# Convolution slabs by AND of 32-bit words, a regroup in longer pieces, and new turn tables

## The diff under test

1. **Slabs.** `same` becomes a mask of 32-bit integers (-1 on the diagonal, else 0), and a slab is the AND of the mask with the taps, read as 32-bit words that hold two taps each. An instruction covers 9 x 32 x 2 words of 4 bytes where it covered 36 x 32 elements of 2 bytes. The columns of a slab are now in the order (channel, offset) instead of (offset, channel), and `cvo` puts them right as it reads PSUM (every fourth column).
2. **Regroup.** `ustage` now has 136 columns for each of the 4 phases and 4 blocks, the blocks next to each other, and U likewise. One transfer moves 32 partitions x 1088 bytes (4 blocks x 136 columns x 2 bytes): 32 pieces. The 8 leading columns are put into the staging area by a DVE copy before the transfer (`ush`), and the last 8 are kept for the next group by another (`ust`). The halo writes its columns to `uH` and has no transfers of its own; group 0's regroup is sent after the halo's `ga`.
3. **Queues.** POOL loads the taps and conv cache, then the cached values, then three weight blocks (two memory K, one memory V), then waits for group 0's regroup and loads both key caches. `same` is loaded by SP. `ANT` of a group's last tile waits for the regroup, since its columns now overlap the staging area; `usp` waits for the last `cv` of the group before.
4. **Turn tables.** All four are replaced (not shown). On PE the first `cv` of each group now stands further ahead. Steps between the last `ga` that feeds it and the first `cv`, before and after: group 0 (from the halo's `ga`): ga4 x4, eb4, uo4, q4 x4, one transposition, k-1 x4, k4 x4, kt4, v-1 x4; now ga4 x4, eb4, uo4. Group 1: 15 S, 6 up0, 4 up4, a PV and a transposition; now 7 S, 4 up0, 2 up4. Group 2: q x4, k x4, v x4, a dn0, a dn4, an S; now q x4, k x3. Group 3: q x4, k x4, kt x4, v, uo, 2 dn1; now q x4, k x4, kt x3, uo, a dn1. On DVE the first two slabs of group 0 stand at about the same place as before, and the third right behind the sample's `u32`, ahead of the memory rows' `na`. The memory K/V steps begin after the same halo steps as before and stand more evenly among the attention steps.

```
@@ in_proj: order of the steps
-        if g >= 1 and g != SAMPLE:
+        if g in (1, 2, 3):
             steps += [("ush", g)]
...
-        if g != SAMPLE:
+        if g in (1, 2):
+            steps += [("ust", g)]
+        if g == HALO:
+            steps += [("ush", 0), ("ust", 0), ("usp", 0)]
+        if g in (1, 2, 3):
             steps += [("usp", g)]
@@ tiles
-        uH = sbf[1][:, 128:256].rearrange("p (o i a) -> p o i a", o=4, i=4)
+        uH = u32[:].rearrange("p a b -> p (a b)").bitcast(BF16)[:, 0:128].rearrange("p (i o a) -> p i o a", i=4, o=4)
-        ustage = lambda g: uH if g == HALO else mixT[:, 4:8, :].rearrange("p o (i a) -> p o i a", i=4)
-        U4 = U[:].rearrange("p (o c) a -> p o c a", o=4)
+        ustage = mix_flat[:, 1920:4096].rearrange("p (i o a) -> p i o a", i=4, o=4)
+        U4 = U[:].rearrange("p (c o) a -> p c (o a)", c=4)
@@ DVE
             def ush(g):
-                dve.wait_ge(*at("cv_mm", g - 1, NCG - 1))
-                copy(out=U[:, :, 0:8], in_=U[:, :, 128:136]).then_inc(*up("ush", g))
+                if g == 0:
+                    dve.wait_ge(*at("u", HALO, 3))
+                else:
+                    dve.wait_ge(*at("ut", g - 1))
+                    dve.wait_ge(*at("wo2_ps", g - 1, 3))
+                copy(out=ustage[:, :, :, 0:8], in_=uH).then_inc(*up("ush", g))
+
+            def ust(g):
+                dve.wait_ge(*at("u", g, 3))
+                dve.wait_ge(*at("ush", g))
+                copy(out=uH, in_=ustage[:, :, :, 128:136]).then_inc(*up("ut", g))
...
-                tt(out=slab[n % 2][:].rearrange("p d (o c) -> p (d o) c", o=4),
-                   in0=same[:].unsqueeze(1).to_broadcast([128, 4 * NSHIFT, 32]),
-                   in1=wph[:, cg, :].unsqueeze(2).to_broadcast([128, 4 * NSHIFT, 32]),
-                   op=ALU.mult).then_inc(*up("slab", g, cg))
+                tt(out=slab[n % 2][:].bitcast(I32).rearrange("p d (c h) -> p d c h", h=2),
+                   in0=same[:].unsqueeze(1).unsqueeze(3).to_broadcast([128, NSHIFT, 32, 2]),
+                   in1=wph[:, cg, :].bitcast(I32).rearrange("p (d h) -> p d h", h=2).unsqueeze(2).to_broadcast(
+                       [128, NSHIFT, 32, 2]), op=ALU.bitwise_and).then_inc(*up("slab", g, cg))
...
-                out = conv_rows(g)[:, :, oc * 128:(oc + 1) * 128].rearrange("p o (g c) -> p g o c", g=4)
-                bias = bdwb[:, oc * 128:(oc + 1) * 128].rearrange("p (g c) -> p g c", g=4)
-                tt(out=out, in0=PA.of["cv", g, oc].rearrange("p (g o c) -> p g o c", g=4, o=4),
-                   in1=bias.unsqueeze(2).to_broadcast([128, 4, 4, 32]), op=ALU.add).then_inc(*up("cv", g, oc))
+                tt(out=conv_rows(g)[:, :, oc * 128:(oc + 1) * 128],
+                   in0=PA.of["cv", g, oc].rearrange("p (c o) -> p o c", o=4),
+                   in1=bdwb[:, oc * 128:(oc + 1) * 128].unsqueeze(1).to_broadcast([128, 4, 128]),
+                   op=ALU.add).then_inc(*up("cv", g, oc))
@@ SP
             def usp(g):
                 sp.wait_ge(*at("u", g, 3))
+                sp.wait_ge(*at("ush", g))
                 if g >= 1:
-                    sp.wait_ge(*at("ush", g))
-                first, n = (0, 8) if g == HALO else (8, 128)
+                    sp.wait_ge(*at("cv_mm", g - 1, NCG - 1))
                 for i in range(4):
                     for c in range(4):
-                        load(out=U4[32 * i:32 * i + 32, :, c, first:first + n],
-                             in_=ustage(g)[32 * c:32 * c + 32, :, i, :]).then_inc(*up("d_u", g, i=4 * i + c))
+                        load(out=U4[32 * i:32 * i + 32, c, :],
+                             in_=ustage[32 * c:32 * c + 32, i].rearrange("p o a -> p (o a)")).then_inc(*up("d_u", g, i=4 * i + c))
@@ POOL
-            weights(BLOCKS[NSLOT:])
+            weights(BLOCKS[NSLOT:NSLOT + 3])
+            caches_to_transpose()
+            weights(BLOCKS[NSLOT + 3:])
```

More of the change, by code:

```diff
@@ L7 @@
 F32 = mybir.dt.float32
+I32 = mybir.dt.int32
 BF16 = mybir.dt.bfloat16
@@ L47 @@
     "wdl": {"d_wdl": 2},
-    "more": {"d_more": 3, "d_jb": 1},
+    "more": {"d_more": 4, "d_jb": 1},
     "jbc": {"jb": 1},
@@ L86 @@
     "ANT": {"an_ps": 1, "aT": 1},
+    "ust": {"ut": 1},
     "usp": {"d_u": 16},
@@ L289, in early_steps @@
     steps = in_proj([EARLY])
-    gate = [x for x in steps if x[0] in ("ush", "ga", "usp")]
+    gate = [x for x in steps if x[0] in ("ush", "ga", "ust", "usp")]
     return [x for x in steps if x not in gate] + gate
@@ L300, in main_steps @@
     own, rest = in_proj([0]), in_proj([HALO, SAMPLE])
-    steps += own[:8] + [("more",), ("ebl", 3), ("ebl", 4)] + own[8:13] + [("rows",)] + [("na", SAMPLE, 0, 0)] + own[13:17] + [("nt", SAMPLE, 0, 0)]
-    steps += [("na", HALO, 0, 0)] + own[17:21] + [("jbc",), ("ebd", 3), ("na", HALO, 1, 0)] + own[21:23] + [("nt", HALO, 0, 0)]
-    steps += [("na", HALO, 2, 0)] + own[23:] + [("nt", HALO, 1, 0), ("na", HALO, 3, 0), ("nt", HALO, 2, 0)]
+    steps += own[:8] + [("more",), ("ebl", 3), ("ebl", 4)] + own[8:12] + [("rows",)] + [("na", SAMPLE, 0, 0)] + own[12:16] + [("nt", SAMPLE, 0, 0)]
+    steps += [("na", HALO, 0, 0)] + own[16:20] + [("jbc",), ("ebd", 3), ("na", HALO, 1, 0)] + own[20:22] + [("nt", HALO, 0, 0)]
+    steps += [("na", HALO, 2, 0)] + own[22:] + [("nt", HALO, 1, 0), ("na", HALO, 3, 0), ("nt", HALO, 2, 0)]
     steps += [("vrs",), ("nt", HALO, 3, 0), ("cc",), ("wdl",)] + rest[:8]
-    steps += [("eb", 3), ("ebd", 4)] + [("lm", "m", mt) for mt in range(2)] + rest[8:21] + [("na", "m", 0, 3)]
-    steps += [("eb", 4), ("ebm",)] + rest[21:26] + [("na", "m", 1, 3), ("nt", "m", 0, 3)] + rest[26:] + [("nt", "m", 1, 3)]
+    steps += [("eb", 3), ("ebd", 4)] + [("lm", "m", mt) for mt in range(2)] + rest[8:23] + [("na", "m", 0, 3)]
+    steps += [("eb", 4), ("ebm",)] + rest[23:28] + [("na", "m", 1, 3), ("nt", "m", 0, 3)] + rest[28:] + [("nt", "m", 1, 3)]
     steps += [("ckT", t) for t in range(4)] + [("cmT", mt) for mt in range(2)] + [("cuT",)]
@@ L345 @@
 TURNS = {
[29 rows of a table removed]
-    "ACT": [(0, 6), (1, 20), (2, 3), (0, 112), (3, 1), (0, 3), (3, 2), (0, 2), (3, 2), (0, 6), (3, 1), (0, 6), (3, 2),
[21 rows of a table removed]
-    "DVE": [(2, 3), (3, 12), (0, 43), (1, 1), (0, 28), (1, 1), (0, 38), (1, 2), (0, 18), (1, 10), (0, 5), (1, 2),
[22 rows of a table removed]
[32 rows of a table added]
+    "ACT": [(0, 119), (3, 1), (0, 1), (3, 1), (0, 1), (3, 1), (0, 1), (3, 2), (0, 2), (3, 1), (0, 4), (3, 1), (0, 2),
[24 rows of a table added]
+    "DVE": [(0, 47), (1, 1), (0, 5), (1, 1), (0, 36), (1, 1), (0, 3), (1, 1), (0, 4), (1, 1), (0, 1), (1, 1), (0, 15),
[25 rows of a table added]
 }
@@ L537, in named @@
             return name + "_last"
-        if name == "d_u" and key[0] == HALO:
-            return name + "_halo"
         if (step, *key) in EARLY_STEPS:
@@ L619, in build @@
     wph_d = dt_in("wph", [128, NCG, 4 * NSHIFT]).ap()
-    same_d = dt_in("same", [128, 32]).ap()
+    same_d = nc.dram_tensor("same", [128, 32], I32, kind="ExternalInput").ap()
     bdwr_d = dt_in("bdwr", [1, 512]).ap()
@@ L673, in build @@
         wph = sb("wph", [128, NCG, 4 * NSHIFT], BF16)
-        same = sb("same", [128, 32], BF16)
-        far = sb("far", [128, 8], F32)
+        same = sb("same", [128, 32], I32)
         lng = sb("lng", [128, 512], F32)
@@ L1010, in cv @@
                 for d in range(NSHIFT):
-                    m = mm(PA.of["cv", g, oc][:, first:first + 128], lhsT=U[:, cg, d:d + 128], rhs=w[:, d, :],
+                    m = mm(PA.of["cv", g, oc][:, first:first + 128], lhsT=U[:, cg % 4 * 4 + oc, d:d + 128], rhs=w[:, d, :],
                            start=(d == 0), stop=(d == NSHIFT - 1))
@@ L1446, in ebd @@
                 dve.wait_ge(*at("d_eb", jt))
-                tt(out=t, in0=t, in1=far[:].unsqueeze(2).to_broadcast([128, 8, 128]),
+                tt(out=t, in0=t, in1=far.unsqueeze(2).to_broadcast([128, 8, 128]),
                    op=ALU.subtract).then_inc(*up("eb_hi", jt, i=0))
@@ L1520, in ga @@
                         dve.wait_ge(*at("wo2_ps", g - 1, 3))
-                    tt(out=ustage(g)[:, oc], in0=src.rearrange("p (a i) -> p i a", i=4),
+                    to = uH[:, :, oc, :] if g == HALO else ustage[:, :, oc, 8:136]
+                    tt(out=to, in0=src.rearrange("p (a i) -> p i a", i=4),
                        in1=s.rearrange("p (a i) -> p i a", i=4), op=ALU.mult).then_inc(*up("u", g, oc))
@@ L1531, in u32_ @@
                 n, tail = GROUPS[g].n, nq_tail(g)
+                if g == 3:
+                    dve.wait_ge(*at("ush", g))
                 tt(out=utail(g)[:, oc, :], in0=projected(g).of["ga", g, oc][:, n - tail:n],
@@ L1756, in more @@
                 load(out=valid[:], in_=valid_d).then_inc(*up("d_more", i=0))
-                load(out=far[:], in_=far_d.partition_broadcast(128)).then_inc(*up("d_more", i=1))
+                load(out=far, in_=far_d.partition_broadcast(128)).then_inc(*up("d_more", i=1))
```

(17 more changed lines are left out.)

16 lines of the change are left out of this document (9 added, 7 removed), and 153 rows, old and new, of the table TURNS.

## What the kernel has to compute

```
z = rms_norm(x, g_mix_pre) @ w_in            # q | k | v | ga | gb, 512 columns each
u = ga * sigmoid(gb)                         # 512 channels
c = depthwise_conv(u, w_dw, width 31) + b_dw # causal: token t sees u[t-30 .. t]
c = silu(group_layer_norm(c))                # 8 groups of 64 channels
x = x + rms_norm(concat(rms_norm(attn(q,k,v)), rms_norm(c)) @ w_out)
x = x + rms_norm(memory_attention(x))
x = x + rms_norm(relu(rms_norm(x) @ w_up)**2 @ w_down)
```

## Where the time went without the edit

| | |
|---|---|
| time, median of 3 runs | 1257.43 us (1255.61 to 1259.05) |
| the profiled execution's own time | 1265.23 us |
| its span on the slowest core (core 6) | 1264.2 us |
| spans of the eight cores | 1246.2 to 1264.2 us |
| PE busy | 1077.6 us, 85% |
| DVE busy | 628.2 us, 50% |
| ACT busy | 684.7 us, 54% |

### Its profile

How to read it: one execution, slowest core, us unless ns; L and a number is a source line. 1 busy time by engine, 2 the same in 40 slices (tenths; PEclk the granted TensorE clock), 3 DMA queues, 4 the chain that set the end, 5 groups by cost and what they waited for, 6 DMA issues and landing times.

```text
span 1264.2 us, 20605 instructions; the slowest of 8 cores (1246.2 to 1264.2 us)
## 1 busy us (share of the span) xinstructions
PE 1077.6 (85%) x6640; PEld 538.8 (43%) x6748; DVE 628.2 (50%) x918; ACT 684.7 (54%) x1519; POOL 102.5 (8%) x153
## 2 busy tenths in 40 slices
PE   3859864679968899999998699999898799999997
PEld 2435532234436434444454344444354344444443
DVE  2454867623718751432559655534468652353113
ACT  3443675456457755553457765654358764536333
POOL 2020000000200000010010101011000000000000
PEclk9959966899978688899999899999899899999999
DMA  9999654593997328549597978989975143357441
GB/s 185 187 144 143 116 130 109 90 226 69 185 226 191 67 79 155 105 84 196 172 175 197 254 157 196 237 179 272 253 250 184 67 150 135 109 199 237 169 153 67
DMA packets 102808, 205.34 MB, mean 162 GB/s; under 512 B 20946, under 2 KB 77184, under 8 KB 91536
## 3 DMA queue, kind: packets, MB, share of 16 engines
q0 software_dynamic: 72176, 148.05, 54.2%
q1 hardware_dynamic: 30528, 55.98, 15.4%
HBM read 211.20 MB, written 49.54 MB: 206 GB/s over the span
## 4 chain that ended last, share of the span: by engine, by line
PE 57%; DMA 11%; DVE 10%; ACT 10%; issue 9%; SPq 1%; ACTq 0%; POOL 0%; DVEq 0%; another core or an unknown queue 0%; POOLq 0%
PE p_PB L852 15%; PE p_PB L1104 12%; PE p_PA L858 10%; PE p_PA L852 10%; DMA s_ring<-w_in 3%; PE p_PA L1104 2%; DMA copies<-s_ring 2%; DMA s_ring<-wdn 2%; DVE s_slab L1585 2%; PE p_PA L972 2%; PE p_PT L915 2%; PE p_PA L1011 1%; ACT s_junk L1159 1%; DMA s_U<-s_mixT 1%; ACT s_P L1259 1%
## 5 line engine op out<-in xcount | busy, mean ns | idle before, releaser
L852 PE MATMUL p_PB<-s_hnB,s_ring 128*128 128x512 bf16 (+1 forms) x1060 | 244.5, 383 | 2.9 <-ACT s_tCB L1392 1.0
L1104 PE MATMUL p_PB<-s_ring,s_hid 128*128 128x512 bf16 x870 | 211.9, 397 | 11.6 <-ACT s_hid L1394 5.2
L852 PEld LDWEIGHTS p_PB<-s_hnB,s_ring 128*128 128x128 bf16 x1088 | 107.2, 100 | 122.6 <-issue 21.8
L1736 DVE TENSOR_TENSOR s_acc<-s_acc,p_PB 128x512 f32<-128x512 f32 x84 | 57.0, 685 | 193.8 <-PE p_PB L1104 193.7
L852 PE MATMUL p_PA<-s_UV,s_ring 128*128 128x512 bf16 x625 | 145.8, 392 | 5.1 <-DMA s_ring<-w_in 2.3
L1392 ACT ACTIVATE s_tCB<-p_PB 128x512 f32<-128x512 f32 (+1 forms) x160 | 82.1, 513 | 110.5 <-PE p_PB L852 105.5
L1104 PEld LDWEIGHTS p_PB<-s_ring,s_hid 128*128 128x128 bf16 x896 | 89.4, 101 | 121.5 <-issue 39.8
L858 PE MATMUL p_PA<-s_ring,s_mixT 128*128 128x512 bf16 x498 | 117.3, 389 | 4.9 <-DVE s_mixT L1677 1.8
L852 PEld LDWEIGHTS p_PA<-s_UV,s_ring 128*128 128x128 bf16 x640 | 63.7, 100 | 84.0 <-issue 20.7
L1585 DVE TENSOR_TENSOR s_slab<-s_same,s_wph 128x1152 bf16<-128x1152 bf16 x64 | 84.5, 1351 | 22.7 <-PE p_PA L1011 22.7
L972 PE MATMUL p_PA<-s_UV,s_KR 128*128 128x256 bf16 x320 | 63.2, 300 | 30.5 <-ACT s_P L1256 14.6
(11 more groups left out here) (245 smaller groups left out, 1420.6 us busy)
## 6 DMA issues: line engine op xcount, KB each, us to landing
s_ring<-copies POOLq DMA_DIRECT2D x60, 1024.0 KB, 6.6
copies<-s_ring POOLq DMA_DIRECT2D x27, 1024.0 KB, 13.6
s_ring<-wup POOLq DMA_DIRECT2D x16, 1024.0 KB, 16.0
s_ring<-wdn POOLq DMA_DIRECT2D x16, 1024.0 KB, 17.9
s_ring<-w_in POOLq DMA_DIRECT2D x10, 1024.0 KB, 17.0
s_xt<-xh SPq DMA_DIRECT2D x16, 512.0 KB, 11.5
y<-s_acc SPq DMA_DIRECT2D x14, 512.0 KB, 4.2
s_gbc<-gpost SPq DMA_DIRECT2D x12, 512.0 KB, 10.7
```

The costliest lines, as they stand in the source:

```text
L852: m = mm(out[:, 0:n], lhsT=w[:, kc, oc * 128:(oc + 1) * 128], rhs=src[:, kc, c0:c0 + n], start=(kc == 0), stop=(kc == 7))
L1104: m = mm(out[0:r, :], lhsT=hidden(g)[:, (8 * c + kc) % 12, ti * 128:ti * 128 + r], rhs=w[:, kc, :], start=(kc == 0 and (c == 0 or not whol ...
L1736: tt(out=a, in0=a, in1=PB.of["dn", g, c, half, ti][0:r, :], op=ALU.add).then_inc(*up("acc", g, c, half, ti))
```

## A guess before measuring

PE bounds the kernel, busy 1077.6 of 1264.2 us, and only its 187 us without work can shrink. Terms −9 −10 +2 +10 −1 +1.5 −4 = −10.5 gave 1247 us from a median of 1257.43; range 1231 to 1266.

## Measured

The edit saved 0.88% of the run time.

The changed kernel takes 1243.9 us (median of 20 runs) where the kernel before takes 1257.0 (20 runs): a ratio of 0.9912, 95% interval 0.9893 to 0.9931, 11 us or 0.9% faster. The medians lie 13 us apart; the ratio is 11 us because it compares the means of those executions in which no die ran at a lower granted clock, and two of the changed kernel's took 1257 and 1258. The forecast was 1247. How far its terms held is another matter: the two halves of the regroup term missed in opposite directions, no gain by the store is shown, and a part that was left unpriced is larger than any that was priced.

A forecast was written before the change was run, and what follows sets the result against it.

The forecast's parts named there:

- the regroup term: PE's waits for U: +10 us in group 0, −1 in group 1, +1.5 in group 2, 0 in group 3.
- Slabs, −9: DVE slabs as ANDs at 0.75 us, saving 38 us of DVE; −9 us on the chain (0 to −20).
- Rival (c): DVE slabs: the AND is slow, 1.07 to 1.21 us, slab terms −3 and −3, 1260 us; chance 0.09.
- Queue, −10: Freed DVE time starts work behind slabs sooner; a third off 28.7 us of PE's waits on normalised rows: −10 us.
- Evacuation, +2: DVE's cvo reads PSUM at every fourth word: 0.3 us more each of 16, half on the path, +2 us.
- Issue: 16 × 0.45 = 7.2 us: SP's issue of a regroup's 16 transfers: fewer pieces bring it to 7.2 us (6.9 to 12.8), from 12.8.
- Landing: Regroup transfers' landing kept as before at 9.7, 10.0 and 6.4 us, since the rings are shared with weights.
- main case: Whole kernel with all terms as summed, −10.5 us: 1247 us, range 1238 to 1254; chance 0.45.
- rival (a): Regroup gets no faster, issue 12.8 and landing 9.7 us stay: +9.5 us in all, 1267 us; chance 0.15.
- two of the signs: Forecast wrong if an issue stays at 0.67 us, or PE's idle in groups 1 to 3 stays while DVE falls 38.
- (d): Regroup transfers land quickly, 3.8 us, with 8192 fewer pieces in the rings: 1229 us; chance 0.18.
- Memory store, −4: Memory K/V store, 8.16 us on the chain at 153.20, eased by earlier, wider-spaced K/V steps: −4 us (0 to −8).

The follow-up runs named there:

- experiment 1: Changed kernel with multiplied slabs and old evacuation: 1.0059, 17.6 us above the changed kernel; kernel before with AND slabs and new evacuation alone: 0.9965, 4.4 us faster.
- experiment 3: Changed kernel with U laid out as before, each transfer 128 pieces of 272 bytes instead of 32 of 1088: 1.0049, 16 us slower.

## Review

### Why the prediction was right, and where its steps were not

**Slabs, −9: the instruction right, its worth a matter of the order.** 0.752 us against the 0.75 forecast, 37 us off DVE. PE's waits for slabs fell by 6.9 us; taking the AND out of the changed kernel costs 17.6 (15 to 21 with the intervals), as much as this term and the next together, and in the old order it brought 4.4. The rule of the Trainium skill that I set against it ("Vector Engine (DVE) Microarchitecture Reference", "Measured stream behaviour on trn2") would have made it 1.07 us; words read twice in place cost nothing in these rows, 1.31 ns a column against 1.34 in L1597. Rival (c) falls.

**Queue, −10: the number right, the cause not.** The waits on normalised rows came to 19.0 us, the forecast's 19. Not the freed DVE time did it but the new order (experiment 1): that this number came out is luck.

**Evacuation, +2: nothing.** 688 ns against 685. I took about half of what L1521 pays, which reads two strided sources and writes bf16; the one strided source in PSUM of this instruction has no price.

**Regroup: both terms mis-sized, one each way.** Issue: 16 × 0.45 = 7.2 us forecast, 11.0, 13.5 and 14.2 measured (11.1, 12.4 and 11.8 in the mean of the cores). That term failed; I laid the 0.67 us to pieces, and by experiment 3 less than 0.1 us of it is theirs. Landing: kept at 9.7, 10.0 and 6.4, measured 5.4, 6.5 and 6.3. In group 0 the errors nearly cancel: 84.5 + 17.3 = 101.8 forecast for a complete U, 94.84 + 5.08 = 99.9 in the chain, and the wait is 10.4 for 12:

```profile
94.84 5.08 DMA s_U<-s_mixT
```

In group 1 it is 11.0 for 6: issue 6 us longer, landing 4 shorter, the cover 9.2 us and not 12, and DVE's smaller backlog, by which I had cut the wait, did not help. In group 2 the landing was as assumed and only the issue erred, by 7 us; the wait is 9.4 for 1.5. Against before that is 21 us more in the mean, where my sum had 10.5. The price of U, +21, lies halfway between my main case (+10.5) and rival (a) (+30.5), which had the issue nearly right and the landing wrong. By two of the signs that I had named for a wrong forecast it was one: the issue stayed near 0.67, and PE's waits in the stages of groups 1 and 2 stayed (54.4 us before, 55.6 after) while DVE shed its work. The range that I gave, 1231 to 1266, also does not reach its own ends, (d) at 1229 and (a) at 1267.

**Memory store, −4: not gone.** It is on the chain still, 3.8 us later and as long, against the earlier trace rows:

```profile
156.96 8.24 DMA mko<-s_tCB
```

**Turn tables: not priced, and worth about 15 us in the last stage.** I wrote that I price "only the place I can see". The last stage is 15 to 19 us shorter with every kernel that has the new tables (350.4 to 354.5) and with none that has the old (369.8 to 370.6); even the old slabs cost it only 3. Of this 3.5 us are the two `dn` steps done earlier. With my terms as measured alone (slabs −7, rows −8, U +21, the rest 0) the kernel would have come out 6 us slower. In one stretch of that stage, on core 6 before and core 0 after:

```profile
960.00:1020.00 60.00, 46.60 (x325) 23.38 (x328) 40.73 (x82) 43.71 (x100) 2.12 (x4) 0.91 0.34 124
```

```profile
960.00:1020.00 60.00, 50.84 (x335) 25.26 (x339) 39.10 (x73) 48.08 (x111) 2.64 (x5) 1.00 0.24 89
```

PE is busy 4 us more, at the full granted clock; over all eight cores 48.6 us became 53.3, though the stretches do not hold the same steps. So the forecast's 1247 is right by luck, by errors that cancel: some 10 us too little for U and 4 that never came from the store, against about as much from an order that I had not compared for the last group. Which entries of the tables make the last stage shorter wasn't tried.

### What to carry to other kernels

Price an instruction in the order of steps in which it will run: one and the same AND was worth 4, 18 and 24 us in three orders. When a transfer's user is moved forward, compare the ready work queued behind it with issue plus landing; here setting some dozen steps back behind ready work brought 24 us, twice what the whole change did. And compare all stages of a new order, the last as well as the first, mean over the cores: the slowest core of one execution can be 12 us off in a stage because its granted clock was lower there, 0.85 against 0.93 here.

### What the runs showed of the hardware

- A regroup transfer between parts of SBUF landed in a median 5.4 to 6.2 us as 32 pieces of 1088 bytes and in 8.0 to 9.8 as 128 pieces of 272 bytes (groups 0 to 2, mean of the cores' medians); in group 3 it was 8.1 and 7.6. Its issue took SP 0.58 to 0.65 us and 0.66 to 0.72. A quarter of the pieces thus shortens the issue by a tenth: SP's queue was still held for 10.4 to 15.5 us by sixteen transfers in the changed kernel.
- A VectorE AND of 576 four-byte columns with both sources repeated in place took 752 ns; an addition that reads one PSUM source at every fourth word took 688 ns, as much as in order (685), where L1521, with one such source in PSUM and one in SBUF, takes 1077.
- The first regroup of the changed kernel started at 84.4 to 88.9 us, from core to core and run to run, behind one and the same code.
